# A decode step's second gate tile waits on TensorE for five turned pages of the next keys

## The chip, the cores and the metric

The kernel runs on one core of a Trainium2 chip. The metric is the device time of one execution in microseconds. Before the change it is 653.96 us (median of three runs, 653.65 to 655.82).

## What is computed

One layer of a decoder on 256 prompt tokens and on 8 sequences with 4 new tokens each, whose past of 1024 positions lies in a paged cache (8 pages of 128 positions per sequence). Two kinds of attention share one normalised input, are merged through sigmoid gates, and a convolutional feed-forward follows.

```python
h = rmsnorm(x, nrm_a)
qa, ka, va, qd, kd, vd = project(h, w_in_l)
oa, ob = attend(qa, ka, va, qd, kd, vd)      # MoBA (block-sparse) and differential attention
g = sigmoid(h @ w_gate); ga, gb = split(g)
x = x + (ga * (oa @ w_out_a) + gb * (ob @ w_out_b)) @ w_out
x = x + conv_ffn(rmsnorm(x, nrm_f))
```

For the new tokens, the attention reads the paged keys and values:

```python
kfull = pool_k[page_table]                   # 8 pages a sequence
kmean = mean of each 256-position block; the 3 best of 4 blocks are attended (MoBA)
s = q . k * scale + bias;  p = softmax(s);  o = p . v
```

## The kernel before

The time of the kernel has three large parts: projections with float32 products split in three (up to 104 us), the decode loop (about 112 to 330 us), and the output products with the feed-forward (to the end). The change touches the decode loop.

Each engine has its own program, written out by hand; engines meet through semaphores that count up. The loop runs over `b` = 0 to 7, the sequences; beside it go 16 units `u` of attention on the prompt and 16 gate tiles, two of each in one step (`u = 3 + 2b` and `u + 1`), used as work for PE while the decode chain waits elsewhere.

On PE, a step has this order. `s_keys(b + 1)` scores the next sequence's keys (L745, 64 matmuls of 256 columns); it waits until all eight pages of these keys are turned (`k_turned`, counted by VectorE, one per page). Then `p_first(u)` (L685, L686: prompt scores), `s_sums`, `s_values` in two halves (L780, L786) with `s_stats` and `s_maxima` between them (L752, L753, L757), `p_second(u)` (L694 to L696 turn probabilities, L707 and L708 mix them), the first gate tile `p_gate(u)` (L572: eight products of 288 columns in float32), `s_turn_out(b)` (L792), `p_first(u + 1)`, `p_second(u + 1)` and the second gate tile `p_gate(u + 1)`. The next step starts with `s_keys(b + 2)`.

On VectorE, a step has: statistics of the scores (L1364 to L1370), selection and maxima (L1376 to L1397), the softmax's turning (L1405), scaling (L1417), four pages of keys for `b + 2` turned in place (`s_turn_keys`, L1240), prompt work (L1312, L1324, L1303), `s_take` (L1426 to L1429), and the other four pages (L1240).

ScalarE takes the exponentials (L1019 for the decode rows, L983 and L985 for the prompt), copies each gate tile out of PSUM (L996) and, after each odd gate tile, issues the load of later gate weights (L901). SP issues the loads of keys (L422, after the scores have used the one buffer of keys) and of values (L427, after the value products have used theirs). GpSimd lays out the next queries (L503) once the scores are done.

Of the kernel before, what the change touches and what calls it, by code (L numbers as in the profile page):

```python
# [35 lines left out]
DB, T = 8, 4  # L36
# [3 lines left out]
NPG = PAST // PAGE  # L40
# [111 lines left out]
def build(nc, a, out):  # L152
    with ExitStack() as ctx:
# [3 lines left out]
        def sem(name):  # L157
            return ctx.enter_context(nc.semaphore(name))
# [137 lines left out]
        k_turned = sem("k_turned")  # L296
# [49 lines left out]
        def slot_gate(s):  # L346
            return wbuf[:, s, 0:2048].rearrange("p (k n) -> p k n", k=8)
# [209 lines left out]
        def _(pe):  # L557
# [10 lines left out]
            def tile(bank, weights, moving, opens=True, stop=True, after=None, signal=normed):  # L568
                for k, (w, x) in enumerate(zip(weights, moving)):
                    if after is not None:  # L570
                        pe.wait_ge(signal, after + k + 1)
                    last = mm(ps[:, bank, 0:TOK], w, x, start=(opens and k == 0),  # L572
                              stop=(stop and k == len(moving) - 1))
                return last
# [114 lines left out]
            def p_turn(v):  # L689
                u = RESULT[v]  # L690
                pe.wait_ge(p_probs, 2 * (v + 1))
                if v >= 1:
                    pe.wait_ge(p_pt, v)
                turn(ps[:, 4, 0:P], pS[:, u % 4, 256:384], ident)  # L694
                turn(ps[:, 4, P:2 * P], pS[:, u % 4, 0:P], ident)
                turn(ps[:, 4, 2 * P:3 * P], pS[:, u % 4, P:2 * P], ident).then_inc(p_turned, 1)  # L696

            def p_mix(v):
                kind, o = v // 8, (v // 2 if v < 8 else v - 4)
                if kind == 0:  # L700
                    rows, cols = slice(64 * (v % 2), 64 * (v % 2) + 64), slice(HD * v, HD * v + HD)
                else:
                    rows, cols = slice(0, P), slice(P * (v - 8), P * (v - 8) + P)
                if o >= 1 and (kind == 1 or v % 2 == 0):
                    pe.wait_ge(p_taken, o)
                pe.wait_ge(p_pt, v + 1)
                mm(ps[rows, 6, 0:256], vnat[:, 0, kind, cols], pPT[:, v % 2, 0:256], start=True, stop=False)  # L707
                mm(ps[rows, 6, P:256], vnat[:, 1, kind, cols], pPT[:, v % 2, 256:384], start=False, stop=True  # L708
                   ).then_inc(p_mixed, 1)

            def p_first(u):

                if u < 16:
                    p_score(u)

            def p_second(u):

                if u == 2:
                    pe.wait_ge(own_done, 1)
                if u - 2 in RESULT:  # L720
                    p_turn(RESULT.index(u - 2))
                if u - 3 in RESULT:
                    p_mix(RESULT.index(u - 3))

            def p_gate(m):

                if m == 0:
                    pe.wait_ge(q_copied, 2)
                if m < 16:
                    pe.wait_ge(w_in[m // 2 % 2], W_GATE + 16 * (m // 4 + 1))  # L730
                    pe.wait_ge(in_taken, 4 + T_GATE + m)
                    tile(7, [slot_gate(m // 2 % 2)[:, k, m % 2 * P:m % 2 * P + P] for k in range(DT)], h
                         ).then_inc(tile_ready, 1)

            def s_keys(b):

                if b >= 1:
                    pe.wait_ge(stats_ready, b)
                pe.wait_ge(z_ready, b * 8 + 8)
                pe.wait_ge(k_turned, b * NPG + NPG)  # L740
                for kind in range(2):
                    for m in range(4):
                        for q in range(4):
                            c0 = ZK * kind + 2 * ZH * q + 32 * m
                            last = mm(ps[32 * q:32 * q + 32, 0, HALF * kind:HALF * kind + HALF], Z[:, c0:c0 + 32],  # L745
                                      kblocks[:, :, kind, 4 * q + m, :], start=(m == 0), stop=(m == 3))
                last.then_inc(scored, 1)

            def s_stats(b):

                pe.wait_ge(stats_ready, b + 1)
                mm(ps[:, 1, 0:NBLK], con[:, C_SUM:C_SUM + P], blocksum, start=True, stop=True)  # L752
                turn(ps[0:10, 1, P:2 * P], smax.rearrange("p k n -> p (k n)"), ident).then_inc(stats_turned, 1)  # L753

            def s_maxima(b):
                pe.wait_ge(max_ready, b + 1)
                mm(ps[:, 1, 256:266], mxb.rearrange("p j r -> p (j r)"), ident[0:10, 0:10], start=True, stop=True  # L757
                   ).then_inc(max_turned, 1)

            def s_sums(b, e):  # L760
                if not first(b):
                    pe.wait_ge(o_taken, b * 4)
                pe.wait_ge(s_exped, b * 2 + 2)
                mm(ps[:, 3, 400:402], con[:, C_SUMR:C_SUMR + P], rowsum[:, e], start=True, stop=True
                   ).then_inc(s_summed, 1)

            def s_values(b, e, half):

                def o(kind, par):
                    x = ROWS * (2 * kind + par)  # L770
                    return ps[x:x + ROWS, 2, :]

                if half == 0:
                    pe.wait_ge(pt_act, b + 1)
                    pe.wait_ge(pt_pool, (b + 1) * 8)
                pe.wait_ge(v_in[half], b * P + P)
                for g in range(4 * half, 4 * half + 4, 2):
                    for par in range(2):
                        for kind in range(2):
                            last = mm(o(kind, par), PT[:, e, kind, g + par, :], vals[:, kind, g + par, :],  # L780
                                      start=(g == 0), stop=(par == 1 and g == NPG - 2))
                if half == 0:
                    last.then_inc(v_half, 1)
                else:
                    for kind in range(2):
                        last = mm(o(kind, 0), PT[:, e, kind, NPG, :], vnat[:, 2, kind, :], start=False, stop=True)  # L786
                    last.then_inc(v_used, 1)

            def s_turn_out(b):
                pe.wait_ge(on_ready, b + 1)  # L790
                for p in range(4):
                    last = mm(ps[:, 3, 64 * p:64 * p + 64], On[:, p * P:p * P + P], con[:, C_HALF:C_HALF + 64],  # L792
                              start=True, stop=True)
                last.then_inc(o_turned, 1)
# [10 lines left out]
            for b in range(DB):  # L805
                u, e = 3 + 2 * b, b % 2
                if b < LAST:
                    s_keys(b + 1)
                p_first(u)
                s_sums(b, e)  # L810
                s_values(b, e, 0)
                if b < LAST:
                    s_stats(b + 1)
                s_values(b, e, 1)
                if b < LAST:
                    s_maxima(b + 1)
                p_second(u)
                p_gate(u)
                s_turn_out(b)
                p_first(u + 1)  # L820
                p_second(u + 1)
                p_gate(u + 1)

            pe.wait_ge(o_taken, 4 * DB)
# [780 lines left out]
```

## Time and profile before

| | us |
|---|---|
| median of 3 runs | 653.96 |
| lowest, highest | 653.65, 655.82 |
| profiled execution, its own time | 654.23 |
| its span | 652.1 |
| mean granted clock of TensorE | 0.962 |
| busy: PE, VectorE, ScalarE, GpSimd | 584.7, 391.3, 244.4, 70.0 |

The profile is of one execution. Busy shares are averages over the whole span: PE is busy 90% of it, but in the decode loop it is the waits between the engines that set the pace, so the chain of waits and the timeline of one step say more. The granted clock is given in parts of full speed: 1.00 is 2.4 GHz, 0.50 is 1.2 GHz; matmuls on PE last longer at the lower level.

### The profile page before, as it was taken

The page shows a single profiled execution, that of the slowest core. Times are in us where ns is not written, and L with a number is a line of the kernel's source. Part 1 is how long each engine was busy: PE and PEld are TensorE (multiplying, and loading weights), DVE is VectorE, ACT ScalarE, POOL GpSimd, SP SyncE. Part 2 cuts the span into 40 slices and gives each one's busy share as a digit, 9 for nine tenths or more (in the row PEclk, how much of TensorE's full clock was granted, in tenths as well). Part 3 has the DMA queues.
Part 4 walks back from the last instruction along what each step waited for, and adds up shares of the span by engine and source line. Part 5 has one row for each costly group of instructions (what it writes and reads, how often), then busy time and mean ns, then how long its engine had stood idle before and what let it go on. Part 6 is the DMA issues. An engine that isn't in the chain of part 4 may idle for free.

```text
span 652.1 us, 10595 instructions
## 1 busy us (share of the span) xinstructions
PE 584.7 (90%) x3928; PEld 486.5 (75%) x3928; DVE 391.3 (60%) x792; ACT 244.4 (37%) x523; POOL 70.0 (11%) x171
## 2 busy tenths in 40 slices
PE   5799999889889888696898998799999999799994
PEld 3799997656455454564466776699999999799992
DVE  4554582578576685866437404568878877743414
ACT  3354334314133130230350003467577676533231
POOL 1000004411112111120100000402111100100000
PEclk9999999899899898998998999699999999899997
DMA  8639948969999998986973331744465454375201
GB/s 267 245 107 336 345 145 280 340 231 368 329 381 340 328 373 321 381 316 247 328 216 129 120 108 45 244 130 129 131 205 180 129 164 142 84 209 176 92 1 72
DMA packets 102630, 142.01 MB, mean 218 GB/s; under 512 B 13101, under 2 KB 60345, under 8 KB 102588
## 3 DMA queue, kind: packets, MB, share of 16 engines
q1 hardware_dynamic: 50572, 78.69, 34.5%
q10 hardware_dynamic: 50912, 59.25, 27.2%
q0 software_dynamic: 1104, 3.54, 1.5%
q8 instruction: 23, 0.38, 0.2%
q14 instruction: 19, 0.16, 0.1%
HBM read 137.50 MB, written 6.32 MB: 221 GB/s over the span
## 4 chain that ended last, share of the span: by engine, by line
PE 68%; DVE 19%; DMA 4%; ACT 4%; issue 2%; SPq 1%; ACTq 1%; POOL 0%; DVEq 0%; POOLq 0%
PE ps L610 11%; PE ps L612 11%; PE ps L611 10%; DVE arena_k L1240 10%; PE ps L572 6%; PE ps L745 6%; PE ps L780 4%; PE ps L877 4%; PE ps L879 4%; PE ps L878 4%; DMA wbuf<-in_w_in 2%; DMA wbuf<-in_w_up 1%; DVE arena_s L1473 1%; SPq L427 1%; PE ps L892 1%
## 5 line engine op out<-in xcount | busy, mean ns | idle before, releaser
L610 PE MATMUL ps<-xhi,whi 128*128 128x288 f32 x352 | 106.1, 302 | 5.7 <-POOL xlo L494 5.7
L611 PE MATMUL ps<-xlo,whi 128*128 128x288 f32 x352 | 104.7, 298 | 0.0
L612 PE MATMUL ps<-xhi,wlo 128*128 128x288 f32 x352 | 104.4, 297 | 0.0
L1240 DVE STREAM_TRANSPOSE arena_k<-arena_k 128x1024 f32<-128x1024 f32 x64 | 74.5, 1214 | 0.0
L610 PEld LDWEIGHTS ps<-xhi,whi 128*128 128x128 f32 x352 | 66.6, 189 | 7.2 <-issue 6.1
L572 PE MATMUL ps<-hT,wbuf 128*128 128x288 f32 x256 | 67.2, 417 | 0.0
L612 PEld LDWEIGHTS ps<-xhi,wlo 128*128 128x128 f32 x352 | 67.2, 191 | 0.0
L611 PEld LDWEIGHTS ps<-xlo,whi 128*128 128x128 f32 x352 | 67.0, 190 | 0.0
L745 PE MATMUL ps<-arena_k,arena_s 128*32 128x256 f32 x512 | 39.4, 475 | 24.8 <-DVE arena_k L1240 24.8
L1495 DVE TENSOR_TENSOR wlo<-wbuf,whi 128x1024 fp32r<-128x1024 f32 x44 | 53.5, 1217 | 13.3 <-ACT whi L914 13.3
L572 PEld LDWEIGHTS ps<-hT,wbuf 128*128 128x128 f32 x256 | 48.3, 194 | 13.9 <-issue 1.6
L877 PE MATMUL ps<-fhi,dhi 128*128 128x288 f32 x176 | 52.8, 300 | 4.0 <-issue 4.0
L745 PEld LDWEIGHTS ps<-arena_k,arena_s 128*32 128x32 f32 x512 | 24.1, 134 | 39.6 <-issue 35.0
L878 PE MATMUL ps<-flo,dhi 128*128 128x288 f32 x176 | 52.6, 299 | 0.0
L879 PE MATMUL ps<-fhi,dlo 128*128 128x288 f32 x176 | 52.5, 298 | 0.0
L1019 ACT ACTIVATE arena_s<-arena_s,stats 128x288 f32<-128x288 f32 x16 | 8.4, 527 | 115.8 <-DVE stats L1397 115.8
L1245 DVE TENSOR_TENSOR plo<-wbuf,phi 128x1024 fp32r<-128x1024 f32 x24 | 29.2, 1218 | 34.1 <-ACT phi L943 34.0
L914 ACT CAST whi<-wbuf 128x1024 fp32r<-128x1024 f32 x44 | 46.9, 1065 | 5.8 <-DMA wbuf<-in_w_up 5.8
L610 PE MATMUL ps<-xhi,phi 128*128 128x288 f32 x160 | 47.4, 296 | 0.2 <-DVE plo L1245 0.2
L611 PE MATMUL ps<-xlo,phi 128*128 128x288 f32 x160 | 47.2, 295 | 0.0
L612 PE MATMUL ps<-xhi,plo 128*128 128x288 f32 x160 | 47.1, 294 | 0.0
L1528 DVE SCALAR_TENSOR_TENSOR arena_k<-arena_k,vnat 128x304 f32<-128x304 f32 x44 | 31.9, 725 | 25.2 <-ACT arena_k L1117 24.7
(217 smaller groups left out, 1089.9 us busy)
## 6 DMA issues: line engine op xcount, KB each, us to landing
wbuf<-in_w_up ACTq DMA_DIRECT2D x22, 1024.0 KB, 7.6
arena_k<-in_cache_moba_k SPq DMA_DIRECT2D x64, 256.0 KB, 5.1
arena_k<-in_cache_diff_k SPq DMA_DIRECT2D x64, 256.0 KB, 5.7
arena_v<-in_cache_moba_v SPq DMA_DIRECT2D x64, 256.0 KB, 6.6
arena_v<-in_cache_diff_v SPq DMA_DIRECT2D x64, 256.0 KB, 8.7
wbuf<-in_w_down ACTq DMA_DIRECT2D x8, 1408.0 KB, 6.3
wbuf<-in_w_in ACTq DMA_DIRECT2D x5, 2048.0 KB, 15.2
wbuf<-in_w_gate ACTq DMA_DIRECT2D x8, 1024.0 KB, 13.0
```

The lines of the kernel that those rows point to most:

```text
L572: last = mm(ps[:, bank, 0:TOK], w, x, start=(opens and k == 0), stop=(stop and k == len(moving) - 1))
L610: mm(ps[:, q, 0:TOK], high[:, q, k, :], xhi[:, k, :], start=(k == 0), stop=False)
L611: mm(ps[:, q, 0:TOK], high[:, q, k, :], xlo[:, k, :], start=False, stop=False)
L612: last = mm(ps[:, q, 0:TOK], low[:, q, k, :], xhi[:, k, :], start=False, stop=(k == DT - 1))
L745: last = mm(ps[32 * q:32 * q + 32, 0, HALF * kind:HALF * kind + HALF], Z[:, c0:c0 + 32], kblocks[:, :, kind, 4 * q + m, :], start=(m == 0) ...
L877: mm(bank, dhi[:, p % 3, k, :], fhi(f), start=opens, stop=False)
L878: mm(bank, dhi[:, p % 3, k, :], flo[:, f, :], start=False, stop=False)
L879: last = mm(bank, dlos[p % 3][:, k, :], fhi(f), start=False, stop=ends_it)
L914: copy(whi[:, q], up_weights(par, q)).then_inc(w_high, 1)
L1240: v.transpose(keys[:, g, :], keys[:, g, :]).then_inc(k_turned, 1)
L1495: v.tensor_tensor(wlo[:, q], up_weights(par, q), whi[:, q].bitcast(F32), ALU.subtract).then_inc(w_split, 1)
L1528: vec_own.add(v.scalar_tensor_tensor(out=y, in0=e[:, 1:1 + CONV], scalar=taps[:, 17:18], in1=y, op0=ALU.mult, op1=ALU.add))
```

## The change

On PE, a wait is put ahead of the second gate tile of a step. It holds until five of the eight pages of the keys of sequence `b + 2` are turned. It stands in the steps `b` = 0 to 5; those that follow have no keys of `b + 2`. Nothing else is changed, and no engine's order of work.

```diff
                 s_turn_out(b)
                 p_first(u + 1)
                 p_second(u + 1)
+                if b + 2 < DB:
+                    pe.wait_ge(k_turned, (b + 2) * NPG + 5)
                 p_gate(u + 1)
```

`NPG` is 8, the pages of a sequence; `k_turned` has counted `(b + 2) * 8` when all pages up to sequence `b + 1` are turned. The scores that follow in program order wait for `(b + 2) * 8 + 8`.

## Rows read from the trace of the kernel before

**Rows 1.** Part 4 of the page: the chain that ended last, by engine and line

```profile
PE 68%; DVE 19%; DMA 4%; ACT 4%; issue 2%; SPq 1%; ACTq 1%; POOL 0%; DVEq 0%; POOLq 0%
```

**Rows 2.** The chain in order of time, whole span: start us, us, what

```profile
164.82 5.35 PE ps L745 x64
...
187.27 4.54 DVE arena_k L1240 x4
191.95 5.35 PE ps L745 x64
...
301.87 5.35 PE ps L745 x64
...
324.47 1.93 PE ps L780 x16
```

**Rows 3.** Timeline of PE, 112 to 168 us: start us, us, engine line op

```profile
119.76 0.39 PE L752 MATMUL ps<-stats,con 128*128 128x4 f32 x2 [1.30 <-DVE stats L1370]
...
120.96 0.55 PE L757 MATMUL ps<-con,stats 10*128 10x10 f32 x2 [0.69 <-DVE stats L1379]
121.44 5.62 PE L572 MATMUL ps<-hT,wbuf 128*128 128x288 f32 x16
...
133.24 4.05 PE L572 MATMUL ps<-hT,wbuf 128*128 128x288 f32 x16
139.38 3.66 PE L745 MATMUL ps<-arena_k,arena_s 128*32 128x256 f32 x64 [2.09 <-DVE arena_k L1240]
...
164.82 3.54 PE L745 MATMUL ps<-arena_k,arena_s 128*32 128x256 f32 x36 [2.93 <-DVE arena_k L1240]
```

**Rows 4.** Busy time and clock by stretches: us, PE, PEld, DVE, ACT, POOL, PEclk, DMA, GB/s

```profile
121.00:122.50 1.50, 1.50 (x4) 1.25 (x5) 1.32 (x7) 0.00 (x0) 0.00 (x0) 0.51 0.90 296
137.00:139.00 2.00, 0.28 (x2) 0.00 (x0) 2.00 (x2) 0.40 (x1) 0.00 (x0) 1.00 0.90 289
162.00:164.80 2.80, 0.00 (x0) 0.01 (x1) 2.77 (x5) 0.33 (x1) 0.00 (x0) 1.00 1.06 373
164.80:165.40 0.60, 0.58 (x12) 0.48 (x16) 0.50 (x2) 0.00 (x0) 0.00 (x0) 1.00 1.05 367
165.40:168.80 3.40, 3.40 (x40) 2.18 (x33) 0.00 (x0) 0.00 (x0) 0.00 (x0) 0.50 1.07 384
168.80:170.20 1.40, 1.40 (x25) 0.74 (x17) 0.00 (x0) 0.00 (x0) 0.00 (x0) 0.99 1.02 372
301.80:302.00 0.20, 0.13 (x4) 0.16 (x8) 0.19 (x1) 0.00 (x0) 0.00 (x0) 0.87 1.00 369
```

**Rows 5.** Timeline of all engines, 164 to 193 us, one step

```profile
163.47 1.20 DVE L1240 STREAM_TRANSPOSE arena_k<-arena_k 128x1024 f32<-128x1024 f32 x1
...
170.22 0.69 DVE L1364 TENSOR_TENSOR arena_s<-ps,bias_s 128x512 f32<-128x512 f32 x1 [4.92 <-PE ps L745]
...
177.47 0.53 ACT L1019 ACTIVATE arena_s<-arena_s,stats 128x288 f32<-128x288 f32 x1 [15.15 <-DVE stats L1397]
...
184.56 0.38 PE L708 MATMUL ps<-arena_s,vnat 128*64 128x128 f32 x2
...
184.87 4.15 PE L572 MATMUL ps<-hT,wbuf 128*128 128x288 f32 x16
...
187.19 4.62 DVE L1240 STREAM_TRANSPOSE arena_k<-arena_k 128x1024 f32<-128x1024 f32 x4
...
189.06 0.40 ACT L996 COPY arena_q<-ps 128x288 f32<-128x288 f32 x1 [1.03 <-PE ps L572]
```

**Rows 6.** Timeline of PE, 206 to 345 us: two later steps

```profile
238.66 4.15 PE L572 MATMUL ps<-hT,wbuf 128*128 128x288 f32 x16
246.68 5.35 PE L745 MATMUL ps<-arena_k,arena_s 128*32 128x256 f32 x64 [3.88 <-DVE arena_k L1240]
...
265.23 4.05 PE L572 MATMUL ps<-hT,wbuf 128*128 128x288 f32 x16
274.28 5.35 PE L745 MATMUL ps<-arena_k,arena_s 128*32 128x256 f32 x64 [5.00 <-DVE arena_k L1240]
```

**Rows 7.** Windows of 406 to 418 us, columns as in rows 4

```profile
408.00:411.00 3.00, 0.00 (x0) 0.00 (x0) 2.96 (x4) 0.36 (x2) 0.00 (x0) 0.50 1.08 364
414.00:418.00 4.00, 4.00 (x15) 3.33 (x14) 1.41 (x2) 0.86 (x2) 4.00 (x6) 0.50 1.10 348
```

**Rows 8.** Timeline of PE, 404 to 420 us: the work after that idle

```profile
412.32 0.58 PE L610 MATMUL ps<-xhi,whi 128*128 128x288 f32 x1 [5.67 <-POOL xlo L494]
```

## The prediction

> **What bounds the kernel now.** I began with the chain that ended last. It names PE for 68% of the span and VectorE for 19%, of which 10% is one line, L1240, the turning of pages of keys [rows 1]. The change touches the decode loop alone, so I then followed that chain through the loop in order of time. It repeats: keys' scores on PE (L745), value products, softmax, four pages turned, four more pages turned, and the next keys' scores. Six score stretches from 164.82 to 301.87 us take 5.35 us each [rows 2]; the three between the second and the last are alike. A step is 27.1 us (164.82 to 191.95). So in a step the set of 64 score matmuls starts when the eighth page is turned, and its end releases everything behind it: VectorE sits idle for 4.92 us until it ends [rows 5].
>
> Next, the timeline of one step. The second gate tile starts at 184.87 right behind the small matmuls of L708; it ends near 189.0, and PE then stands until 191.95. The idle before the scores, shown at 164.82, is 2.93 us, with VectorE's eighth page as its releaser; the next two steps show the same 2.93 [rows 3] (its 3.54 us there end where the view is cut). The gate tile is thus finished long before anything needs it: its copy by ScalarE is at 189.06, and ScalarE next waits 15.15 us for VectorE's statistics [rows 5].
>
> Last, the granted clock. The scores take 5.35 us in these six steps and 3.66 us at 139.38 [rows 2, 3]. The windows explain it. At 162.0 to 164.8 PE does nothing; at 165.4 to 168.8 its clock is 0.50, the lower level (1.2 GHz), in the middle of the scores; from 168.8 it is back at 2.4 GHz [rows 4]. One fall of the clock costs the scores 5.35 - 3.66 = 1.69 us. The same happened to a gate tile at 121.44: it took 5.62 us where the one at 133.24 took 4.05, a price of 1.57 us, after two gaps of 1.30 and 0.69 us with little work between them [rows 3, 4]. The gap of 2.09 us ahead of 139.38, among full work, brought no fall [rows 3, 4].
>
> **The change part by part.** It adds one wait on PE in six of eight steps (b = 0 to 5), ahead of gate tiles 4, 6, ... 14, and moves nothing in program order. Nothing is removed; the wait instruction itself has no price that can be seen next to these.
>
> When does the wait end? Pages are turned in 1.20 us, four in 4.62, so one follows another by (4.62 - 1.20)/3 = 1.14 us [rows 5]. The last of the four ends at 187.19 + 4.62 = 191.81 and the scores start 0.14 later. Page five therefore ends 3 x 1.14 = 3.42 us earlier, at 188.39, and the gate tile can start at 188.53. It started at 184.87 before, so the wait really holds PE, for 3.66 us. In the later steps the tile has been ready longer still: the idle before the scores is 3.88 us once and 5.00 us twice [rows 6], and the same arithmetic (246.68 - 3.42 = 243.26 against 238.66; 274.28 - 3.42 = 270.86 against 265.23) gives holds of 4.6, 5.6 and 5.6 us.
>
> What is queued behind the wait on PE: the eight products of the gate tile, then the scores of the next keys. All that VectorE needs to turn pages five to eight (the prompt scores L685, the turned outputs L792) stands ahead of it, so there is no circle, and pages are turned when they were. ScalarE's copy of the gate comes some 4 to 5 us later and falls into its 15 us of idling [rows 5]; without that cover its delay would be the tile's. It issues no load after an even gate tile, so no DMA moves. Key loads on SP and GpSimd's query copies wait for the scores' end and shift with it.
>
> Now the sum, counted from the moment t when page five lets PE go. Before, the scores ended at t + 3.42 + 5.35 = t + 8.77. After, gate tile and scores stand back to back: 4.05 + 3.66 = 7.71 us at 2.4 GHz [rows 3] (a tile with other small work behind it shows 4.15, of which 0.1 overlaps that work [rows 5]), plus c, the price of a fallen clock. The gate tile is longer than three pages, so the scores begin 0.6 us behind the eighth page even at full clock. The effect per step is c - 1.06. All hangs on c. The change closes the gap ahead of the scores, but opens a longer one ahead of the gate tile: 3.6, 3.6, 3.6, 4.5, 5.5 and 5.5 us, where the six gaps of before, 2.93 to 5.00 us, each cost a fall [rows 3, 4, 6]. So I expect the fall in all six steps, with the low stretch mostly on the gate tile. Both rows of its price are near, 1.57 (gate tile) and 1.69 (scores); I take 1.6. Bounds: no fall, c = 0 (a gain of 1.06 a step); and a longer stretch. For that the nearest row is at 406 to 418 us: after an idle of 5.67 us the clock stayed at 0.50 through the idle and through work until 418 [rows 7, 8], some 5.7 us of work at half speed, c = 2.85.
>
> With c = 1.6: +0.54 us a step, six steps, **+3.2 us**. Each step's delay goes straight on, as the chain runs through the scores in every step, up to the last transfer of values at 324.47 [rows 2], whose issue waits for value products behind the last scores. The profiled execution was 654.23 us (span 652.1 and 2.1 around it), 0.3 over the median of the runs; 654.23 + 3.2 = **657.5 us**.
>
> One thing stands against a single c. The fall does not sit at a fixed place: the scores that begin at 164.82 keep the full clock for 0.6 us, those that begin at 301.87 for 0.1 us [rows 4]. Had it come earlier still, a part of the low stretch would have passed in the idle and cost nothing. That is the third rival below. The Trainium skill, "TensorE: Matmul & The Clock Gate", section "What's actually happening", has a rule on it: the activity monitor runs freely and is not restarted by the kernel's work. By that rule c would differ from step to step and from run to run; the two places of the fall agree with it.
>
> **The rivals.**
>
> *The clock holds (faster).* Nothing stands between gate tile and scores, so if the clock survives the gap ahead of the gate tile, c = 0 and the scores end 1.06 us earlier. Six steps: -6.4, 647.8 us; if only the three gaps of 3.6 us are survived, -3.2 + 1.6 = -1.6, 652.6 us. It decides at whether 3.6 us of idling directly between two stretches of full work keep the clock. For: 2.09 us did, and two gaps of 1.30 and 0.69 us with little between them did not, so length alone doesn't rule it [rows 3]. Against: 2.93 us did not, three times out of three, and the new gaps are all longer. Chance 0.08.
>
> *A second low stretch (slower still).* With gaps of 4.5 to 5.5 us the clock can fall inside the gap, and the little work in that low stretch may not bring it back, as at 406 to 418 [rows 7, 8]. Then c = 2.85 in the last three steps: 3 x 0.54 + 3 x 1.79 = +7.0, 661.2 us; in one or two of them, 658.7 to 660.0. Against: in the two gaps of 5.00 us of before there was one low stretch alone, since the scores cost 5.35 us there too [rows 2, 6]. Chance 0.20.
>
> *Part of the low stretch passes idle (no change).* The clock falls in the gap, a microsecond or so before the tile starts, and a low stretch like that at 165.4 to 168.8 [rows 4] has only about 2.1 us of work in it: c near 1.06, and the gain and the price cancel, 654.2 us. The fall at 302.0, close to the start of the work, leans this way, that at 165.4 does not [rows 4]; and it needs most of the six steps to be so placed. Chance 0.18.
>
> *The wait is over before PE comes to it.* Then nothing changes. The trace excludes it: the tile starts 3.5 us before page five is turned [rows 5]. Chance 0.01.
>
> *DMA or VectorE takes over.* Only a gain could be eaten so. VectorE is idle 4.92 us under the scores, and PE waits for values only at 324.47 (2.5 us), in the last step [rows 2]. It changes no chance.
>
> **How the numbers follow.** The forecast (the fall in each of six steps, on the gate tile) has 0.53. Of it I give a tenth to less than +1.9 us, since some of the six falls may lie partly in the idle. With 0.3% of 654 us, 1.96 us, as about what a measurement of this kernel tells from no change, slower is 0.48 + 0.20 + a little of the third rival, 0.70; within it 0.05 + most of 0.18 and the milder clock-holds case, 0.23; faster 0.07. The range runs from the cancelled case, 654.2, taken from the runs' median rather than the profiled execution and so 0.3 to 0.4 lower, to the second low stretch in three steps, 661.2: 653.8 to 661.2. That leaves out the clock-holds case and the outer ends of the two others.
>
> **What would show it.** Right: no idle ahead of L745 in six steps; an idle of 3.6 to 5.5 us ahead of the second gate tile, released by L1240; that tile at 5.6 us or more and the scores at 3.7; steps of 27.7 us (28.1 in the later ones) where 27.1 and 27.6 stand; ScalarE's waits unchanged. Wrong: gate tiles of 4.05 us and a clock of 1.00 from 184 to 197 us (the clock holds); scores still over 5 us behind a slow gate tile (second stretch); some steps shorter and some longer (phase). A new idle elsewhere in the loop would mean that a consumer of the gate tile has been overlooked.

## The result and the profile after

The changed kernel takes 661.92 us (median of four runs, 659.64 to 662.59), the kernel before 653.86 us beside it. The ratio is 1.011, with an interval of 1.0079 to 1.0142: slower, clear of the 0.3% that a measurement can tell. The forecast was 657.5 us, 0.6% slower, with a range up to 661.2 us; the median lies 0.7 us above that range (the ratio, taken on the 653.96 us of the forecast, gives 661.2). The direction came out as forecast. The mechanism did in the first three of the six steps; in the last three the second rival's longer low stretch came instead, and the forecast rise was less than half of what was measured. Executions in a slower state, one of 674.12 us of the kernel before and one of 1348.17 us of the wait in the last three steps among them, are in none of the ratios below.

The profiled execution of after took 662.59 us (span 660.7), against 654.23 (652.1) of before. Behind the change, the lines of after have numbers two higher: L1242 turns the pages there. In the kernels of the experiments the numbers shift a little too. First the chain of the page, which answers to [rows 1]:

```profile
PE 71%; DVE 16%; DMA 5%; ACT 4%; issue 2%; SPq 1%; ACTq 0%; POOL 0%; DVEq 0%; POOLq 0%
```

The chain in order of time (start us, us, what) answers to [rows 2]:

```profile
6.76 11.94 DMA wbuf<-in_w_in
...
163.23 5.84 PE ps L572 x16
...
246.87 7.06 PE ps L572 x16
```

And the timeline of PE in the loop, with the idle ahead of an instruction and its releaser in brackets, answers to [rows 3, 5, 6]:

```profile
141.26 3.66 PE L745 MATMUL ps<-arena_k,arena_s 128*32 128x256 f32 x64 [2.10 <-DVE arena_k L1242]
...
163.23 5.84 PE L572 MATMUL ps<-hT,wbuf 128*128 128x288 f32 x16 [3.53 <-DVE arena_k L1242]
169.00 3.66 PE L745 MATMUL ps<-arena_k,arena_s 128*32 128x256 f32 x64
...
246.87 7.06 PE L572 MATMUL ps<-hT,wbuf 128*128 128x288 f32 x16 [4.48 <-DVE arena_k L1242]
...
276.30 6.01 PE L572 MATMUL ps<-hT,wbuf 128*128 128x288 f32 x16 [5.41 <-DVE arena_k L1242]
...
304.67 7.17 PE L572 MATMUL ps<-hT,wbuf 128*128 128x288 f32 x16 [5.40 <-DVE arena_k L1242]
311.77 3.66 PE L745 MATMUL ps<-arena_k,arena_s 128*32 128x256 f32 x64
```

The idle ahead of L745 is gone in six steps. It has moved ahead of the second gate tile (3.53, 3.53, 3.53, 4.48, 5.41, 5.40 us), where the forecast had 3.6, 3.6, 3.6, 4.5, 5.5, 5.5. The scores take 3.66 us in every step. The gate tiles pay: 5.84, 5.84, 5.80, 7.06, 6.01 and 7.17 us, where a warm one shows 4.15. (The second and the third step, not shown, are like the first.)

From the end of the scores at 144.92 (141.26 + 3.66) to that of the last at 315.43, the six steps take 170.5 us; before they took from 143.04 to 307.22, 164.2 us. So 6.3 of the profile's 8.4 us were lost in the loop. The loop also started 1.9 us later (141.26 against 139.38), and nothing of the change is at work there: the first load of weights took 11.94 us on the chain, where the profile of before shows 10.16. The small rest (0.2 us by the times, 0.4 by the spans) lies behind the loop.

The clock, in windows of after (us from and to, length, busy of PE, PEld, DVE, ACT, POOL, PEclk, DMA share, GB/s), answers to [rows 4]:

```profile
163.10:164.10 1.00, 0.87 (x4) 0.71 (x5) 1.00 (x2) 0.00 (x0) 0.00 (x0) 0.98 1.06 371
164.10:167.50 3.40, 3.40 (x9) 2.40 (x8) 3.05 (x6) 0.00 (x0) 0.00 (x0) 0.50 1.06 372
...
191.40:194.70 3.30, 3.30 (x9) 2.30 (x8) 3.27 (x6) 0.00 (x0) 0.00 (x0) 0.50 1.06 372
...
218.70:222.00 3.30, 3.30 (x7) 2.44 (x8) 3.30 (x4) 0.00 (x0) 0.00 (x0) 0.50 1.06 372
...
246.00:252.90 6.90, 6.03 (x13) 4.26 (x14) 4.88 (x7) 0.05 (x1) 0.00 (x0) 0.51 1.06 375
...
273.30:280.20 6.90, 3.90 (x8) 2.86 (x9) 6.70 (x18) 0.98 (x4) 0.00 (x0) 0.51 1.06 372
...
300.60:310.90 10.30, 6.23 (x13) 4.46 (x14) 7.88 (x21) 0.98 (x4) 0.00 (x0) 0.50 0.98 360
```

In the first step the clock falls at 164.1, 0.8 us after the tile has begun, and the low stretch is all work (3.40 of 3.40 us busy). In the fourth it falls at 246.0, 0.9 us before the tile begins, and stays low until 252.8. In the fifth it falls at 273.3, 3.0 us before the tile, and stays low until 280.1. In the sixth it falls at 300.6, 4.1 us before the tile, and stays low until 310.8.

The six falls stand 27.3 us apart (164.1, 191.4, 218.7, 246.0, 273.3, 300.6), as they did before the change (165.4 to 302.0). The tiles start 27.7 to 29.4 us apart, so from step to step the fall comes earlier against its tile: 0.8 us after the tile's start, 0.4 after it, at the start, then 0.9, 3.0 and 4.1 us ahead of it. Before, the scores started 27.1 to 27.6 us apart, and each fall stayed in their first microsecond. Why the falls keep that distance is not tested here.

### The profile page after: what moved, and what is told of

It reads as the page before. It is cut to its first block, busy times and chain, and to the rows that moved or that the text cites. A ratio compares the mean times of both kernels' runs of the same rounds, so it can differ in the third digit from the quotient of the medians.

```text
span 660.7 us, 10595 instructions
## 1 busy us (share of the span) xinstructions
PE 588.1 (89%) x3928; PEld 487.1 (74%) x3928; DVE 391.1 (59%) x792; ACT 244.4 (37%) x523; POOL 69.8 (11%) x171
## 4 chain that ended last, share of the span: by engine, by line
PE 71%; DVE 16%; DMA 5%; ACT 4%; issue 2%; SPq 1%; ACTq 0%; POOL 0%; DVEq 0%; POOLq 0%
PE ps L572 12%; PE ps L610 11%; PE ps L611 10%; PE ps L612 10%; DVE arena_k L1242 7%; PE ps L745 4%; PE ps L780 4%; PE ps L879 4%; PE ps L881 4%; PE ps L880 4%; DMA wbuf<-in_w_in 2%; DMA wbuf<-in_w_up 1%; DVE arena_s L1475 1%; SPq L427 1%; PE ps L894 1%
## 5 line engine op out<-in xcount | busy, mean ns | idle before, releaser
L572 PE MATMUL ps<-hT,wbuf 128*128 128x288 f32 x256 | 80.4, 477 | 25.9 <-DVE arena_k L1242 25.9
L572 PEld LDWEIGHTS ps<-hT,wbuf 128*128 128x128 f32 x256 | 56.5, 227 | 45.2 <-DVE arena_k L1242 27.2
L1242 DVE STREAM_TRANSPOSE arena_k<-arena_k 128x1024 f32<-128x1024 f32 x64 | 74.5, 1214 | 0.0
L1522 DVE TENSOR_TENSOR dlo<-wbuf,dhi 128x1408 fp32r<-128x1408 f32 x16 | 26.5, 1660 | 25.3 <-ACT dhi L1099 25.2
L879 PEld LDWEIGHTS ps<-fhi,dhi 128*128 128x128 f32 x176 | 33.6, 191 | 4.2 <-issue 4.2
## 6 DMA issues: line engine op xcount, KB each, us to landing
wbuf<-in_w_gate ACTq DMA_DIRECT2D x8, 1024.0 KB, 12.8
```

What stands on the lines that cost most here:

```text
L879: mm(bank, dhi[:, p % 3, k, :], fhi(f), start=opens, stop=False)
L1242: v.transpose(keys[:, g, :], keys[:, g, :]).then_inc(k_turned, 1)
```

## The experiments

All of them are timed beside the kernel before on the same chip, whose median there was 654.95 to 656.33 us; so each is told by its ratio. The matmuls that fill an idle write into the PSUM bank of the scores while it is free, and nothing reads what they write.

### Work in the hold: is the loss the clock?

```diff
+            def fill(n):
+                for _ in range(n):
+                    mm(ps[:, 0, 0:P], ident, con[:, C_SUM:C_SUM + P], start=True, stop=True)
...
                 if b + 2 < DB:
+                    fill((15, 15, 15, 19, 23, 23)[b])
                     pe.wait_ge(k_turned, (b + 2) * NPG + 5)
                 p_gate(u + 1)
```

> The changed kernel, with 15 to 23 matmuls of 128 columns that nothing reads put on PE ahead of the new wait, so that PE works through the hold. If the loss is the fallen clock (theory), the gate tiles behind the wait take 4.05 us, the scores end 1.06 us earlier than before the change in each of six steps: 653.9 - 6.4 = about 647.5 us. If the loss is the order alone (rival: the gate tile stands in the way of the scores whatever the clock), the time stays near 661 us, and the gate tiles stay slow.

Measured: ratio 0.9931 (0.9899 to 0.9963), 4.5 us faster than before and some 9 to 12 faster than the changed kernel, with more instructions. The profiled execution (647.18 us) is one of the fastest of its ten. Timeline of PE and windows of this kernel:

```profile
161.30 4.15 PE L572 MATMUL ps<-hT,wbuf 128*128 128x288 f32 x16
165.38 3.66 PE L745 MATMUL ps<-arena_k,arena_s 128*32 128x256 f32 x64
...
225.99 1.92 PE L780 MATMUL ps<-arena_v,arena_s 128*32 128x512 f32 x16 [1.26 <-DMA arena_v<-in_cache_diff_v]
```

```profile
145.00:300.00 155.00, 153.09 (x1171) 103.67 (x1167) 112.21 (x303) 39.86 (x141) 23.78 (x90) 1.00 1.01 358
```

The clock is 1.00 over the whole loop, the tiles take 4.15 us, and from the start of the tile to that of the scores it is 4.08 us, where the changed kernel has 5.77. The order alone costs nothing, and the loss is the clock's. The gain fell short of the 6.4 us because PE waits 1.26 us for values at 225.99: the rival "DMA takes over", to which the prediction gave no chance of its own, eats a part of it. The six steps take 159.2 us, 5.0 less than before; 6 x 1.06 - 1.26 = 5.1.

### Work in the gap ahead of the scores, in the kernel before

```diff
                 p_gate(u + 1)
+                if b + 2 < DB:
+                    for page in (5, 6, 7):
+                        pe.wait_ge(k_turned, (b + 2) * NPG + page)
+                        fill(4)
```

> The kernel before, with four matmuls of 128 columns that nothing reads after each of pages five, six and seven, ahead of the scores. If the clock alone made the scores 5.35 us (theory), they take 3.66 us in the first three steps: -5.1 us, and as much in the last three if the fill with 1.5 us of idle left suffices there: 653.9 - 10.1 = 643.8 us at best, 648.8 if only three. The rival (scores are slow behind the turned pages for another cause, say reading what VectorE has just written) expects 5.35 us and 654 us or a little more.

Measured: ratio 0.9892 (0.9845 to 0.9938), 7.1 us faster; the profiled execution (643.38 us) is the fastest of four. Timeline of PE:

```profile
163.98 3.66 PE L745 MATMUL ps<-arena_k,arena_s 128*32 128x256 f32 x64
...
171.65 1.92 PE L780 MATMUL ps<-arena_v,arena_s 128*32 128x512 f32 x16 [0.56 <-DMA arena_v<-in_cache_diff_v]
...
294.45 3.66 PE L745 MATMUL ps<-arena_k,arena_s 128*32 128x256 f32 x64
```

The scores take 3.66 us in all six steps, the last three among them. So the clock alone made them 5.35. The loop gains 8.3 us of the 10.1, since in four steps PE then waits 0.31 to 0.56 us for the transfer of values (1.6 us in all). The gap that the change tried to use was worth this much, and it wanted work in it, not a wait elsewhere.

### The wait in three of its six steps

```diff
-                if b + 2 < DB:
+                if b < 3:
                     pe.wait_ge(k_turned, (b + 2) * NPG + 5)
```

> The new wait in the first three of its six steps alone (gaps of 3.6 us). Theory: one low stretch a step that lies wholly in work, +0.6 us each as in the changed kernel's profile: +1.8 us, 655.7. The rival that the loss grows with the idle and is paid by each of the six steps alike expects half of the whole loss, +3.6 us.

Measured: ratio 1.0059 (1.0032 to 1.0086), 3.9 us slower. That is the rival's 3.6, and the theory's 1.8 lies outside the interval (2.1 to 5.6 us). The profile shows why the theory failed. The six steps of the profile are 3.3 us longer (167.5 against 164.2).

```profile
161.27 5.84 PE L572 MATMUL ps<-hT,wbuf 128*128 128x288 f32 x16 [3.53 <-DVE arena_k L1242]
...
248.31 6.50 PE L745 MATMUL ps<-arena_k,arena_s 128*32 128x256 f32 x64 [3.87 <-DVE arena_k L1242]
...
277.05 5.79 PE L745 MATMUL ps<-arena_k,arena_s 128*32 128x256 f32 x64 [5.00 <-DVE arena_k L1242]
...
305.09 5.35 PE L745 MATMUL ps<-arena_k,arena_s 128*32 128x256 f32 x64 [5.00 <-DVE arena_k L1242]
```

```profile
246.00:247.20 1.20, 0.00 (x0) 0.00 (x0) 1.20 (x2) 0.00 (x0) 0.00 (x0) 1.00 1.07 373
247.20:254.00 6.80, 5.69 (x56) 3.11 (x60) 1.65 (x4) 0.00 (x0) 0.00 (x0) 0.51 0.94 336
```

The three steps with the wait behave as expected (tiles of 5.84, 5.84, 5.72 us). But the three without it have changed too: their scores take 6.50 and 5.79 us, in place of 5.35. The fall itself came where it came in the kernel before, at 247.3; windows of before:

```profile
246.70:247.30 0.60, 0.60 (x12) 0.45 (x16) 0.56 (x2) 0.00 (x0) 0.00 (x0) 1.00 1.05 365
247.40:250.70 3.30, 3.30 (x36) 2.08 (x32) 0.00 (x0) 0.00 (x0) 0.00 (x0) 0.50 1.08 388
```

But the steps ahead are longer, and the scores, which began at 246.68, 0.6 us before that fall, now begin at 248.31, 1.0 us after it, and the clock stays low until 254. Both expectations left this out. The loss is not confined to the steps that hold the wait.

The counterpart has the wait in the last three steps alone (`if 3 <= b and b + 2 < DB:`).

> The new wait in the last three of its six steps alone (gaps of 4.5 to 5.4 us). Theory: the fall comes inside the gap and a second low stretch follows in some steps, as in the changed kernel's profile, where these steps are 1.8, 0.8 and 1.9 us longer than before: +4.5 us, 658.4; by where the falls land between +2 and +6. The rival that all six steps pay alike expects +3.6 us.

Measured: ratio 1.0094 (1.0058 to 1.013), 6.1 us slower, just above the theory's bounds (2 to 6); its 4.5 lies in the interval (3.8 to 8.5 us), the rival's 3.6 just below it. In its profile the scores of the first three steps take 5.35 us as before, and the three tiles, which start at 244.30, 272.87 and 300.82, take 6.21, 5.58 and 6.95 us. The low stretches:

```profile
241.70:248.50 6.80, 4.20 (x9) 3.06 (x10) 6.47 (x16) 0.98 (x4) 0.00 (x0) 0.50 1.06 372
269.00:275.80 6.80, 2.93 (x6) 2.18 (x7) 6.60 (x18) 0.98 (x4) 0.00 (x0) 0.50 1.06 372
299.70:306.50 6.80, 5.68 (x12) 4.11 (x13) 5.13 (x7) 0.30 (x2) 0.00 (x0) 0.50 1.00 368
```

The clock falls 2.6, 3.9 and 1.1 us ahead of the tiles, and each low stretch lasts 6.8 us. The earliest fall costs the least here, because most of its low stretch passes idle: only 2.93 us of it are work. The six steps of that profile are only 3.0 us longer than those of before, so a part of the 6.1 lies outside of what this one execution shows. Between "all steps alike" and the theory this pair does not decide by its times, as the intervals overlap; by its profiles the steps that hold the wait lose 1.8 us when they are the first three and 3.1 us when they are the last three.

### The changed kernel again

> The changed kernel once more, beside the kernel before on the same chip. Theory: every step holds one fallen clock, some of the last three a second low stretch, and where the falls land varies from run to run, so the loss is again some 6 to 8 us and its profile shows the slow gate tiles (5.6 to 7.2 us), with the long ones perhaps in other steps. A rival that ties the 7 us tiles to fixed steps (the fourth and the sixth) expects them there again.

Measured: ratio 1.0092 (1.0062 to 1.0121), 6.0 us slower. A third time, beside the kernel of even gaps:

> The changed kernel beside it on the same chip. Theory: again 0.9 to 1.1% over the kernel before, and 2 to 4 us over the kernel with even gaps.

Measured: ratio 1.0074 (1.0039 to 1.0109), a little under the expected 0.9 to 1.1%. It was also expected 2 to 4 us over the kernel of even gaps (below) and came out 1.9 us under it, with overlapping intervals. The tiles of this last profile:

```profile
120.66 4.15 PE L572 MATMUL ps<-hT,wbuf 128*128 128x288 f32 x16
...
215.21 5.59 PE L572 MATMUL ps<-hT,wbuf 128*128 128x288 f32 x16 [3.53 <-DVE arena_k L1242]
...
243.16 6.96 PE L572 MATMUL ps<-hT,wbuf 128*128 128x288 f32 x16 [4.47 <-DVE arena_k L1242]
...
272.48 5.96 PE L572 MATMUL ps<-hT,wbuf 128*128 128x288 f32 x16 [5.41 <-DVE arena_k L1242]
...
300.81 7.14 PE L572 MATMUL ps<-hT,wbuf 128*128 128x288 f32 x16 [5.41 <-DVE arena_k L1242]
```

All three profiles of the changed kernel have the same six tiles within 0.3 us, 7 us in the fourth and the sixth. My theory had the long ones wander; they do not, and the rival that ties them to fixed steps was right for this kernel. They are no property of those steps, though: with the wait in the last three alone, the fourth tile took 6.21 us. The six steps take 170.5, 170.0 and 170.0 us. What wanders lies outside the loop. Ahead of it, the first gate tile took 4.15 us here, 6.93 in the second profile and 5.78 in the first, and the loop's first scores ended at 141.5, 146.1 and 144.9 us; behind it, this profile is 2.4 us shorter than the two others. So the execution shown here took 656.38 us, against 663.38 and 662.59.

The third tile, 5.59 us here and 5.80 in the first profile, shows a small thing about the fall. Windows of this profile from just before that tile's start at 215.21:

```profile
214.80:215.20 0.40, 0.00 (x0) 0.00 (x0) 0.40 (x2) 0.00 (x0) 0.00 (x0) 0.50 1.06 379
214.90:218.20 3.30, 2.99 (x6) 2.18 (x7) 3.30 (x4) 0.00 (x0) 0.00 (x0) 0.51 1.06 373
```

The clock is low already 0.4 us before the tile starts (it fell at 214.7). It came back at 218.2, and the tile was 0.2 us cheaper for it: that much of the low stretch passed in the idle.

### How little work keeps the clock?

```diff
                 p_gate(u + 1)
+                if b + 2 < DB:
+                    pe.wait_ge(k_turned, (b + 2) * NPG + 6)
+                    fill(4)
```

> The kernel before, with four unread matmuls of 128 columns behind page six alone, 0.85 us of work that cuts the idle ahead of the scores in two (0.6 and 1.4 us in the first three steps, up to 2.5 and 1.4 later). If the single idle's length decides (one theory), the clock holds in at least the first three steps, scores 3.66 us there: -5.1 us, 650.8 on the scale of 655.9 measured last. If the share of work in the stretch around decides, the last three steps still fall and perhaps some of the first.

Measured: ratio 0.9943 (0.9906 to 0.9981), with executions from 647.73 to 657.84 us. In the profile:

```profile
161.40 1.16 PE L798 MATMUL ps<-con 128*128 128x128 f32 x8 [0.58 <-DVE arena_k L1247]
163.75 5.31 PE L745 MATMUL ps<-arena_k,arena_s 128*32 128x256 f32 x64 [1.19 <-DVE arena_k L1247]
```

There the idle is cut into 0.58 and 1.19 us, and still the scores took 5.15 to 5.35 us in each of the six steps. An idle of 2.09 us ahead of full work did not lower the clock at 139.38 [rows 3]. So the length of the single idle does not decide, and the theory that it does has failed. The second profile of the changed kernel agrees. At the same place in the loop an idle of 2.19 us came with a fall, where 2.10 us at 141.26 had not:

```profile
140.76 5.35 PE L745 MATMUL ps<-arena_k,arena_s 128*32 128x256 f32 x64 [2.19 <-DVE arena_k L1242]
```

The median is 3.7 us better than before by the ratio, but the profiled execution is at that median (652.62 us), shows no warm scores, and its six steps take 163.8 us against 164.2. So the loop does not explain the gain in it. The fastest executions (647.7 to 649.9 us) have a mean granted clock of 0.970 to 0.972, where this one has 0.964; some of their scores may have been warm, but no trace of them was taken.

### Even gaps: where does the second low stretch come from?

```diff
                 if b + 2 < DB:
+                    fill((0, 0, 0, 4, 9, 9)[b])
                     pe.wait_ge(k_turned, (b + 2) * NPG + 5)
```

> The changed kernel, with 4, 9 and 9 unread matmuls of 128 columns at the start of the hold in the last three of the six steps, so that their idle ahead of the gate tile is about 3.6 us as in the first three. If the second low stretch comes of the longer idle (theory), no gate tile takes over about 6 us and the loss is the forecast's: some +0.6 us a step, +3.5 us in all. If it has another cause (rival: every later step is slower by its second kind of prompt work, whatever the idle), tiles of 7 us and a loss of 6 to 8 us stay.

Measured: ratio 1.0103 (1.0062 to 1.0144), where the changed kernel beside it had 1.0074: no better. By its time the theory fails. The profile says where:

```profile
249.17 6.98 PE L572 MATMUL ps<-hT,wbuf 128*128 128x288 f32 x16 [3.39 <-DVE arena_k L1247]
...
278.51 5.84 PE L572 MATMUL ps<-hT,wbuf 128*128 128x288 f32 x16 [3.40 <-DVE arena_k L1247]
...
306.71 5.53 PE L572 MATMUL ps<-hT,wbuf 128*128 128x288 f32 x16 [3.40 <-DVE arena_k L1247]
```

```profile
246.00:248.00 2.00, 0.00 (x0) 0.00 (x0) 1.87 (x12) 0.63 (x3) 0.00 (x0) 1.00 1.05 372
248.00:254.90 6.90, 5.73 (x12) 4.16 (x13) 5.18 (x7) 0.35 (x2) 0.00 (x0) 0.51 1.06 374
...
278.80:282.20 3.40, 3.40 (x8) 2.33 (x8) 3.37 (x5) 0.00 (x0) 0.00 (x0) 0.50 1.06 373
```

With an idle of 3.4 us in each, the sixth tile fell from 7.17 to 5.53 us, but the fourth still took 6.98. The difference is in the windows: at the fourth tile the clock falls 1.1 us before the tile begins and stays low until 254.9; at the fifth it falls 0.3 us after the tile has begun, and is back at 282.2. That fits the profiles of after and of the wait in three steps as well: where the fall came 0.9 us or more ahead of the work, the clock stayed low for about twice as long or more (6.8 to 10.2 us); where it came at most 0.5 us ahead, or later, it was back after 3.4. The length of the idle only bounds how far ahead the fall can come. In this profile the loop takes 168.4 us, 2 less than that of the changed kernel, as the six tiles say; the measured time did not follow. It was 665.01 us for this execution, whose first gate tile, ahead of the loop, took 7.11 us: the loop's first scores end at 147.4, 2.5 us later than in the profile of after, and what follows the last scores takes 347.3 us against 345.3. Why the other executions were no faster is open; no trace of them was taken.

### A version that beats both: scores in two halves

```diff
-                pe.wait_ge(k_turned, b * NPG + NPG)
-                for kind in range(2):
+                for g0, g1 in ((0, 4), (4, NPG)):
+                    pe.wait_ge(k_turned, b * NPG + g1)
+                    for kind in range(2):
...
+                                at = HALF * kind + 32 * g0
-                            last = mm(ps[32 * q:32 * q + 32, 0, HALF * kind:HALF * kind + HALF], Z[:, c0:c0 + 32],
-                                      kblocks[:, :, kind, 4 * q + m, :], start=(m == 0), stop=(m == 3))
+                                last = mm(ps[32 * q:32 * q + 32, 0, at:at + 32 * (g1 - g0)], Z[:, c0:c0 + 32],
+                                          kblocks[:, g0:g1, kind, 4 * q + m, :], start=(m == 0), stop=(m == 3))
```

> The kernel before with the scores in two halves: those of pages one to four behind the second gate tile, those of five to eight when these are turned. Real work takes the place of the filling matmuls, and half of the scores leaves the chain. Theory: no fall (idle of about 1.1 us), the scores end 1.9 us after the eighth page in place of 5.35: 3.5 us a step if nothing else is late. But the filled kernel already waits 0.35 to 0.56 us for values in four steps, so the transfer of values becomes the bound for most of what goes beyond it: between -8 and -13 us, about -10. If the clock were not the cause, the halves alone would give 2.7 us a step.

Measured: ratio 0.9827 (0.9783 to 0.9871), 11.4 us faster than the kernel before, within the expected 8 to 13, and some 17 faster than the changed one beside it.

```profile
161.83 1.96 PE L747 MATMUL ps<-arena_k,arena_s 128*32 128x128 f32 x64
164.74 1.95 PE L747 MATMUL ps<-arena_k,arena_s 128*32 128x128 f32 x64 [0.95 <-DVE arena_k L1242]
...
172.78 3.30 PE L782 MATMUL ps<-arena_v,arena_s 128*32 128x512 f32 x16 [2.63 <-DMA arena_v<-in_cache_diff_v]
...
268.10 3.44 PE L747 MATMUL ps<-arena_k,arena_s 128*32 128x128 f32 x64 [3.02 <-DVE arena_k L1242]
...
293.69 1.96 PE L747 MATMUL ps<-arena_k,arena_s 128*32 128x128 f32 x64 [3.02 <-DVE arena_k L1242]
```

```profile
200.00:300.00 100.00, 88.92 (x911) 60.19 (x911) 75.98 (x204) 25.97 (x93) 14.87 (x56) 0.97 0.99 356
```

The first half runs behind the gate tile; in the first three steps the idle is 0.95 us, and the second half is 1.95 us. At 172.78 PE waits 2.63 us for values, and the products behind take 3.30 us in place of 1.92: a new wait has brought the fall with it. In two of the six steps (here and 50.9 us later) it is the values that come last. In the other four the chain still runs through the turning of the pages, with an idle of 0.95 to 3.02 us ahead of the second half. The DMA engines are 0.99 busy from 200 to 300 us, but they were 0.97 busy there before the change too, so that share does not say what bounds the loop.

The last two steps have the same idle of 3.02 us at the same place. One was followed by a fall (3.44 us for the half of the scores), the other was not (1.96).

## Why the prediction was right in kind and short in size

**That the wait holds PE, and for how long.** Right: holds of 3.5 to 5.4 us against 3.6 to 5.5 forecast, released by L1242, with no idle left ahead of L745.

**What hides it.** Right. ScalarE's copy of the tile came at 169.10 and its next wait, for VectorE's statistics, still lasted 10.47 us, where [rows 5] has 15.15. VectorE's pages were not held up: the four that end a step began 17.0 us behind the end of the scores (189.68 against 172.66), as before (187.19 against 170.17).

```profile
169.10 0.40 ACT L998 COPY arena_q<-ps 128x288 f32<-128x288 f32 x1 [6.33 <-PE ps L572]
...
179.97 0.54 ACT L1021 ACTIVATE arena_s<-arena_s,stats 128x288 f32<-128x288 f32 x1 [10.47 <-DVE stats L1399]
```

**The sum t + 7.71 + c against t + 8.77.** Right: without a fall (the filled kernel) the loop was 5.0 us shorter, and it lost 1.26 us to the wait for values, so the 1.06 us a step stands (6 x 1.06 = 6.4).

**c, the price of the fallen clock.** Right for the first three steps and mis-sized for the last three. From the start of the tile to that of the scores is 4.08 us warm; in the six steps of after it is 5.77, 5.77, 5.73, 7.00, 5.94 and 7.10 us. So c is 1.69, 1.69, 1.65, 2.92, 1.86 and 3.02 us, 12.8 in all, where I took 6 x 1.6 = 9.6. The sum with these is 12.8 - 6 x 1.06 = 6.5 us, and the loop measured 6.3. The step of the prediction that failed is the choice of one low stretch, c = 1.6 us, for all six steps. What came in the last three was the second rival (chance 0.20, +7.0 us): its c = 2.85 by [rows 7, 8] was right for the fourth and the sixth step and too much for the fifth. I had set it aside because idles of 5.00 us had cost the scores no more than 5.35 [rows 6]. There the fall came after the work had begun, 0.1 us after at 301.87 [rows 4]; that was its place in the step, not a property of the gap. The wait in the first three steps alone showed it: the same gaps of 3.87 and 5.00 us then cost the scores 6.50 and 5.79. What the prediction left out is that the falls stood 27.3 us apart before the change, and that steps made longer than this move the fall out of the work and into the idle.

Half of the work in the low stretch gives the price each time. By the windows that is 3.40 / 2 = 1.7, 6.03 / 2 = 3.0, 3.90 / 2 = 2.0 and 6.23 / 2 = 3.1 us in the first, fourth, fifth and sixth step, where c was 1.69, 2.92, 1.86 and 3.02.

**The third rival, a part of the low stretch passes idle and costs nothing.** Its premise holds: the idle part cost nothing, which saved 0.2 us on the third tile of the last repeat and made the fifth of after cheaper than its neighbours. Its sum took the stretch to be as long as ever (3.4 us), and there it was wrong: with the fall 0.9 us and more ahead of the tile the clock stayed low for 6.8 or 10.2 us, and c was 1.86 to 3.02 in the changed kernel, never near 1.06. The cheapest such tile, with the wait in the last three steps alone, cost 1.4 us (a fall 3.9 us ahead). The rule of the Trainium skill that was weighed, "TensorE: Matmul & The Clock Gate", section "What's actually happening", is borne out by the falls at different places of the steps (0.8 us after the tile's start, 0.9, 3.0 and 4.1 us before it). What I drew from it was wrong twice: the falls inside the loop moved against their tiles by at most 0.5 us between the three profiles of the changed kernel (in the first step 0.3 to 0.8 us after the tile's start), too little to change its price much, and those well ahead of the work were dearer, not cheaper, in all three steps of the changed kernel.

**The first rival, the clock holds.** No step of the three profiles of the changed kernel shows it: 18 idles of 3.53 us and more were all paid.

**The time.** 654.2 + 6.3 for the loop makes 660.5. The other 2 us of the profiled execution are the later start of the loop, which varies between executions of the same kernel. So it is in part luck that 661.9 us came out next to the second rival's 661.2. The steps were 27.7 us in the first three, as forecast, and 29.4, 28.4 and 29.5 in the others, where 28.1 was. Over three comparisons the ratio was 1.011, 1.0092 and 1.0074, that is 4.9 to 7.2 us.

## What to carry to other kernels

Holding back work so that it ends next to a critical burst does not keep TensorE's clock; it moves the idle, and here it made it longer, so that the held work paid the price and stood in the burst's way. What helps is work inside the wait: the same burst cut at the point where half of its operands are there, or even matmuls that nobody reads. Price a fall of the clock also by a row where it fell before the work began, not only by rows where it fell during it. Look where in the steps the falls lie and how far apart, since a longer step moves the work against them. And ask what bounds the loop once the clock holds; here the transfer of values set in, in some steps.

## What the runs showed of the hardware beyond what was expected

- In the loop, a fall from 2.4 to 1.2 GHz 0.9 us or more ahead of the work was followed by a low stretch of 6.8 or 10.2 us, one during the work by 3.4. The price was half of the work in that stretch: 2.9, 1.9 and 3.0 us for falls 0.9, 3.0 and 4.1 us ahead in the changed kernel, 1.4 for one 3.9 us ahead with the wait in the last three steps, and 1.7 for one in the work.
- The falls in the six steps stood 27.3 us apart, before and after the change, though the steps were 27.1 to 29.5 us long.
- An idle of 1.19 us ahead of the scores came with a fall when 0.58 us of idle and 1.16 us of small matmuls stood before it; one of 2.09 us behind a full gate tile did not. An idle of 2.10 us came without a fall and one of 2.19 us at the same place with one; of two idles of 3.02 us ahead of the second half of the scores, one came with a fall and one without.
- The place of the fall within a step repeats between executions of one kernel in the loop (tiles within 0.3 us in three profiles), while ahead of the loop the same tile took 4.15, 5.78 or 6.93 us.
- A change in three steps shifts the steps behind them against the falls: scores of 6.50 us where 5.35 stood.
